# Sparse-attention decoder layer: VectorE's selection chain reordered, the early convolution cut into steps

**Trace summary.** The page is one execution under the profiler, slowest core; times in us unless marked ns, Lnnn a source line. Parts: engine busy times, 40 slices in busy tenths (PEclk is TensorE's granted clock), DMA queues, the critical chain, the costliest instruction groups (busy, mean ns, idle before and its releaser), DMA issues.

```text
span 1979.3 us, 32473 instructions; the slowest of 8 cores (1972.8 to 1979.3 us)
## 1 busy us (share of the span) xinstructions
PE 1908.9 (96%) x12066; PEld 1079.6 (55%) x12066; DVE 559.9 (28%) x1485; ACT 569.5 (29%) x972; POOL 280.5 (14%) x355
## 2 busy tenths in 40 slices
PE   4999999999999999899999999999999999999998
PEld 3444465575575576565445555555444444444687
DVE  5320013324333333534111333332111111111225
ACT  4421215655655655354212000011100001111013
POOL 1001112102112211112111111111111111111200
PEclk9999999999999999899999999999999999999999
DMA  9936625004214211345867777676767677676974
GB/s 230 228 43 68 65 35 52 11 13 44 23 23 44 23 23 23 44 44 54 96 71 79 74 77 77 73 80 72 76 74 84 71 78 76 74 81 87 241 104 150
DMA packets 242105, 147.57 MB, mean 75 GB/s; under 512 B 39456, under 2 KB 236448, under 8 KB 238752
## 3 DMA queue, kind: packets, MB, share of 16 engines
q0 software_dynamic: 235760, 110.17, 52.1%
q1 hardware_dynamic: 6192, 35.31, 5.4%
HBM read 247.24 MB, written 8.39 MB: 129 GB/s over the span
## 4 chain that ended last, share of the span: by engine, by line
PE 93%; DVE 3%; issue 2%; ACT 1%; POOL 0%; DMA 0%; DVEq 0%; SPq 0%; ACTq 0%; POOLq 0%
PE psum L386 92%; PE psum L397 1%; DVE sb_hT L822 1%; DMA sb_R<-xctx 0%; DVE sb_KV L986 0%; DVE sb_oc L905 0%; ACT sb_ex L714 0%; ACT sb_oc L707 0%; POOL sb_ex L1107 0%; DVE sb_R L813 0%; ACT sb_pT L728 0%; DVE sb_KV L983 0%; DVE sb_sm L901 0%; DVE sb_imp L912 0%; POOL sb_pT L1099 0%
## 5 line engine op out<-in xcount | busy, mean ns | idle before, releaser
L386 PE MATMUL psum<-sb_hT,sb_pan 128*128 128x512 bf16 (+2 forms) x4096 | 880.0, 365 | 9.9 <-DVE sb_hT L822 7.6
L386 PEld LDWEIGHTS psum<-sb_hT,sb_pan 128*128 128x128 bf16 x4096 | 399.3, 98 | 413.8 <-issue 19.9
L386 PE MATMUL psum<-sb_hT,sb_KV 128*128 128x512 bf16 (+2 forms) x2048 | 407.8, 360 | 0.0
L386 PE MATMUL psum<-sb_R,sb_KV 128*128 128x512 bf16 (+1 forms) x1328 | 320.4, 350 | 2.7 <-ACT sb_oc L707 1.1
L386 PEld LDWEIGHTS psum<-sb_hT,sb_KV 128*128 128x128 bf16 x2048 | 199.9, 98 | 200.9
L728 ACT ACTIVATE sb_pT<-psum 128x512 bf16<-128x512 f32 x392 | 233.5, 597 | 240.2 <-PE psum L386 239.4
L648 ACT ACTIVATE sb_KV<-psum,sb_cA 128x512 f32<-128x512 f32 (+2 forms) x144 | 92.4, 642 | 689.9 <-PE psum L386 689.8
L386 PE MATMUL psum<-sb_KV,sb_pT 128*128 128x129 bf16 x1728 | 170.8, 222 | 2.4 <-POOL sb_pT L1099 2.1
L386 PEld LDWEIGHTS psum<-sb_R,sb_KV 128*128 128x128 bf16 x1328 | 130.4, 98 | 71.2 <-issue 4.6
L386 PEld LDWEIGHTS psum<-sb_KV,sb_pT 128*128 128x128 bf16 x1728 | 133.1, 99 | 65.6 <-issue 6.0
L1090 POOL DMA_DIRECT2D sb_pan<-w_in x116 | 102.1, 887 | 445.0 <-PE psum L386 410.6
(11 more groups left out here) (108 smaller groups left out, 1078.2 us busy)
## 6 DMA issues: line engine op xcount, KB each, us to landing
sb_pan<-w_in POOLq DMA_DIRECT2D x82, 512.0 KB, 8.7
sb_KV<-w_in POOLq DMA_DIRECT2D x54, 512.0 KB, 10.0
sb_R<-xctx SPq DMA_DIRECT2D x8, 1024.0 KB, 8.3
sb_KV<-xctx SPq DMA_DIRECT2D x8, 1024.0 KB, 13.5
sb_pan<-w_in POOLq DMA_DIRECT2D x32, 256.0 KB, 6.5
sb_pan<-p_conv POOLq DMA_DIRECT2D x16, 512.0 KB, 9.0
sb_KV<-p_attn POOLq DMA_DIRECT2D x16, 512.0 KB, 9.0
sb_hT<-xctx SPq DMA_DIRECT2D x8, 1024.0 KB, 13.3
```

Of the source, the lines that this page charges most:

```text
L386: return pe.matmul(out, lhsT=lhsT, rhs=rhs, start=start, stop=stop, skip_group_check=True)
```

**Old kernel.**

- timed executions: 1979.87, 2292.5 and 2302.21 us (median 2292.5)
- the profiled execution's own time: 1980.92 us
- its span: 1979.3 us
- TensorE matmul, busy: 1908.9 us (96%)
- TensorE weight load, busy: 1079.6 us (55%)
- VectorE, busy: 559.9 us (28%)
- ScalarE, busy: 569.5 us (29%)
- GpSimd, busy: 280.5 us (14%)
- chain of work that ended last: TensorE 93%, VectorE 3%, issue 2%, ScalarE 1%

**Reference program.**

```python
o_cmp, p_cmp = compressed_attention(q, kcb, vcb)
idx = select_blocks(p_cmp, S)          # top 8 of 32 key blocks, by summed p_cmp
o_sel = selected_attention(q, kv(ks), kv(vs), idx)
o_win = window_attention(q, kv(kw), kv(vw))
o_attn = (gb[:, :, 0] * o_cmp + gb[:, :, 1] * o_sel + gb[:, :, 2] * o_win)

def short_conv(u, c_b, c_c, conv_w, conv_b):
    v = c_c * u
    y = conv(v, conv_w)                # 3 taps, each channel by itself
    return c_b * (y + conv_b)
...
return x + y @ w_o                     # then a final rmsnorm
```

**Patch.** In `chain`, the operations that lead to the mask come right after the reciprocal and the gate; the four scalings of compressed results (one for each head) become one operation on 128x512 with a broadcast factor, at the end. In a unit of eight items, compressed values are computed at its third item and not its second. The early convolution, before five operations in a row after the third `cc` chunk, does its first small one there and the other three one by one at the next three items. The convolution's bias is added in the first tap, in the early tiles and in the late ones, so one operation per tile is gone.

```diff
         def cmp_values_at(u, j):
-            return u < 31 and j == ((1 if n_items[u] == 8 else 4) if selects(u + 1) else n_items[u] - 3)
+            return u < 31 and j == ((2 if n_items[u] == 8 else 4) if selects(u + 1) else n_items[u] - 3)
...
+        conv_from = [it for it, (u, j) in enumerate(items) for i in filled(u, j) if chunks[i].seg == "cc" and chunks[i].ci == 2]
...
             def selection(u):
                 ps = ring_bank(("st", u))
-                pe.wait_ge(s_cch, chain0[u + 1])
+                pe.wait_ge(s_cch, chain0[u] + 11)
...
-                dve.wait_ge(s_cch, b + 3)
-                for h in range(4):
-                    acc = oc[:, par, h, 0:128]
-                    dve.tensor_scalar(out=acc, in0=acc, scalar1=gr[:, h:h + 1], scalar2=None,
-                                      op0=ALU.mult).then_inc(s_cch, 1)
-                if not selects(u):
-                    return
...
+                if selects(u):
...
+                    dve.tensor_scalar(out=selb[:, 0:32], in0=imp[:, 2, :], scalar1=-NEG, scalar2=NEG, op0=ALU.mult,
+                                      op1=ALU.add).then_inc(s_cch, 1)
+                dve.wait_ge(s_cch, chain0[u + 1] - 1)
+                dve.tensor_tensor(out=oc[:, par, :, 0:128], in0=oc[:, par, :, 0:128],
+                                  in1=gr.unsqueeze(2).to_broadcast([128, 4, 128]), op=ALU.mult).then_inc(s_cch, 1)
...
                 if br == 1:
-                    dve.wait_ge(s_cch, chain0[u] + 7)
+                    dve.wait_ge(s_cch, chain0[u + 1])
...
-                    dve.tensor_scalar(out=yv, in0=uv[:, :, 0:128], scalar1=cw(0), scalar2=None, op0=ALU.mult).then_inc(s_cv, 1)
-                    for k in (1, 2):
-                        dve.wait_ge(s_cv, cv_at[c.tile, k])
-                        dve.scalar_tensor_tensor(out=yv, in0=uv[:, :, k:k + 128], scalar=cw(k), in1=yv,
-                                                 op0=ALU.mult, op1=ALU.add).then_inc(s_cv, 1)
-                    dve.wait_ge(s_cv, cv_at[c.tile, 3])
-                    dve.tensor_scalar(out=yt, in0=yt, scalar1=cA[:, CA_CB + c.tile:CA_CB + c.tile + 1],
-                                      scalar2=None, op0=ALU.add).then_inc(s_cv, 1)
...
+            def conv_step(tile, k):
...
+                if k == 1:
+                    if tile >= 4:
+                        dve.wait_ge(s_cv, cv_at["z", tile - 4, 1])
+                    dve.tensor_scalar(out=yv, in0=uv[:, :, 0:128], scalar1=cw(0),
+                                      scalar2=cA[:, CA_CB + tile:CA_CB + tile + 1], op0=ALU.mult,
+                                      op1=ALU.add).then_inc(s_cv, 1)
+                else:
+                    dve.scalar_tensor_tensor(out=yv, in0=uv[:, :, k - 1:k + 127], scalar=cw(k - 1), in1=yv,
+                                             op0=ALU.mult, op1=ALU.add).then_inc(s_cv, 1)
...
             for it, (u, j) in enumerate(items):
+                for tile in range(2 * CONV_EARLY):
+                    if 1 <= it - conv_from[tile] <= 3:
+                        conv_step(tile, it - conv_from[tile])
                 for i in filled(u, j):
...
                         conv(i)
+                        if chunks[i].seg == "cc" and chunks[i].ci == 2:
+                            conv_step(chunks[i].tile, 0)
```

More of the change, by code:

```diff
@@ L352, in filled @@
             return [i for i, lo, hi in filling(u, j) if hi == 16]
+        conv_from = [it for it, (u, j) in enumerate(items) for i in filled(u, j) if chunks[i].seg == "cc" and chunks[i].ci == 2]
+        assert all(b - a > 3 for a, b in zip(conv_from, conv_from[1:]))
         ring = [("cs", 0), ("c0", 0), ("c1", 0), ("item", 0), ("item", 1)]
@@ L372, in build_program @@
         cut_at = {key: n + 1 for n, key in enumerate(cuts)}
-        chain0 = [0] + list(itertools.accumulate(15 if selects(u) else 7 for u in range(32)))
+        chain0 = [0] + list(itertools.accumulate(12 if selects(u) else 4 for u in range(32)))
         FN = 8
@@ L377, in build_program @@
         for c in chunks:
-            steps = [(c.tile, k) for k in range(5)] if c.seg == "cc" and c.ci == 2 else []
+            steps = [(c.tile, k) for k in range(4)] if c.seg == "cc" and c.ci == 2 else []
             steps += [("z", c.tile, c.ci)] * (c.seg == "zc")
@@ L901, in chain @@
                 dve.tensor_tensor(out=gr, in0=rd, in1=gsig[:, qt, 4 * g:4 * g + 4], op=ALU.mult).then_inc(s_cch, 1)
-                dve.wait_ge(s_cch, b + 3)
-                for h in range(4):
-                    acc = oc[:, par, h, 0:128]
-                    dve.tensor_scalar(out=acc, in0=acc, scalar1=gr[:, h:h + 1], scalar2=None,
-                                      op0=ALU.mult).then_inc(s_cch, 1)
-                if not selects(u):
-                    return
-                dve.tensor_tensor(out=impw, in0=impw,
-                                  in1=rd.unsqueeze(2).to_broadcast([128, 4, 32]), op=ALU.mult).then_inc(s_cch, 1)
@@ L911, in chain @@
[L911 to L930, removed]
+                if selects(u):
+                    dve.wait_ge(s_cch, b + 3)
+                    dve.tensor_tensor(out=impw, in0=impw,
+                                      in1=rd.unsqueeze(2).to_broadcast([128, 4, 32]), op=ALU.mult).then_inc(s_cch, 1)
+                    dve.wait_ge(s_cch, b + 4)
+                    dve.tensor_reduce(out=imp[:, 0, :], in_=impw.rearrange("p h j -> p j h"), axis=AX.X,
+                                      op=ALU.add).then_inc(s_cch, 1)
+                    dve.wait_ge(s_cch, b + 5)
+                    dve.tensor_tensor(out=imp[:, 1, :], in0=imp[:, 0, :], in1=F1e4[:, qt, :], op=ALU.max).then_inc(s_cch, 1)
+                    dve.wait_ge(s_cch, b + 6)
+                    dve.tensor_tensor(out=imp[:, 1, :], in0=imp[:, 1, :], in1=cvb[:, qt, :], op=ALU.mult).then_inc(s_cch, 1)
+                    dve.wait_ge(s_cch, b + 7)
+                    dve.tensor_tensor(out=imp[:, 1, :], in0=imp[:, 1, :], in1=cvbm1[:, qt, :], op=ALU.add).then_inc(s_cch, 1)
+                    dve.wait_ge(s_cch, b + 8)
+                    dve.max(out=top8[:], in_=imp[:, 1, :]).then_inc(s_cch, 1)
+                    dve.wait_ge(s_cch, b + 9)
+                    dve.scalar_tensor_tensor(out=imp[:, 2, :], in0=imp[:, 1, :], scalar=top8[:, 7:8], in1=cvb[:, qt, :],
+                                             op0=ALU.is_ge, op1=ALU.mult).then_inc(s_cch, 1)
+                    earlier = [v for v in range(u) if selects(v)]
+                    if earlier:
+                        dve.wait_ge(s_sc, ring_no["st", earlier[-1]] + 1)
+                    dve.wait_ge(s_cch, b + 10)
+                    dve.tensor_scalar(out=selb[:, 0:32], in0=imp[:, 2, :], scalar1=-NEG, scalar2=NEG, op0=ALU.mult,
+                                      op1=ALU.add).then_inc(s_cch, 1)
@@ L971, in conv @@
                                              op0=ALU.add, op1=ALU.mult).then_inc(s_ed, 1)
[L972 to L982, removed]
-                    dve.tensor_scalar(out=yv, in0=uv[:, :, 0:128], scalar1=cw(0), scalar2=None, op0=ALU.mult).then_inc(s_cv, 1)
-                    for k in (1, 2):
-                        dve.wait_ge(s_cv, cv_at[c.tile, k])
-                        dve.scalar_tensor_tensor(out=yv, in0=uv[:, :, k:k + 128], scalar=cw(k), in1=yv,
-                                                 op0=ALU.mult, op1=ALU.add).then_inc(s_cv, 1)
-                    dve.wait_ge(s_cv, cv_at[c.tile, 3])
-                    dve.tensor_scalar(out=yt, in0=yt, scalar1=cA[:, CA_CB + c.tile:CA_CB + c.tile + 1],
-                                      scalar2=None, op0=ALU.add).then_inc(s_cv, 1)
                 elif c.seg == "cb":
                     sl = yt[:, c.t0:c.t0 + 512]
-                    dve.wait_ge(s_cv, cv_at[c.tile, 4])
+                    dve.wait_ge(s_cv, cv_at[c.tile, 3])
                     dve.wait_ge(s_mm, mm_at[i])
@@ L1004, in dve_program @@
                 both_values(index["vv", tt, 0])
+            def conv_step(tile, k):
+                ut, yt = ub[tile % 2], yb[tile % 4]
+                cw = lambda k: cA[:, CA_CW + 3 * tile + k:CA_CW + 3 * tile + k + 1]
+                uv = ut.rearrange("p (s w) -> p s w", w=130)
+                yv = yt.rearrange("p (s w) -> p s w", w=128)
+                if k == 0:
+                    dve.wait_ge(s_ed, ed_at[index["cc", tile, 2]])
+                    dve.tensor_scalar(out=ut[:, 0:2], in0=ut[:, 0:2], scalar1=cA[:, CA_HV:CA_HV + 1], scalar2=None,
+                                      op0=ALU.mult).then_inc(s_cv, 1)
+                    return
+                dve.wait_ge(s_cv, cv_at[tile, k - 1])
+                if k == 1:
[7 more added lines that the diff above has]
+                                             op0=ALU.mult, op1=ALU.add).then_inc(s_cv, 1)
             chain(0)
             for it, (u, j) in enumerate(items):
+                for tile in range(2 * CONV_EARLY):
+                    if 1 <= it - conv_from[tile] <= 3:
```

(4 more changed lines are left out.)

**Predicted.** The kernel was taken as bound by TensorE, busy 96% of the span. Waits 8.5, compressed values 2.5 and clock 4 made 15 us at best, taken as 13: 1980 - 13 = 1967 us, range 1956 to 1979.

**Effect.** Run time went down by 0.52%.

Executions in which no die was held back took 1969.84 to 1970.31 us, beside 1979.87 to 1980.23 us of the kernel before: ratio 0.9948, 95% interval 0.9933 to 0.9963, some 10 us. (In other executions of either kernel one die was granted a lower clock, up to 2302.21 us; for that reason the medians over all of them, 2024.87 and 1970.18 us, say nothing of the change, and two executions of the kernel before beside the experiments, 2005.65 and 2008.81 us, are left out of the times and middles given there, while the ratios can count them.)

The account below looks back on a forecast made before the run.

Parts of the forecast that it names:

- the compressed values one item later: Eight-item units: drawing compressed values one item later hides about half of the GpSimd cut's 5.0 us waits, some 2.5 us.
- The waits for mask and results: TensorE's 6.8 us for the selection mask and 2.8 us for a unit's last results: 8.5 of 9.6 us go.
- The bias operations outside attention: Outside about 290 to 940 us VectorE has slack, so the bias operations dropped there bring nothing.
- Some returns as the next wait: Of 15 us at best, some returns as a wait for an exp or a bank, so 13 is taken.
- The rival of the prediction: Mask an item less, conv steps before every chain and finish: new waits, clock lost again, about 1988 us; no separate chance.
- The clock: After the 3.2 and 2.8 us pauses the granted clock fell, losing 5.1 us; without them about 4 us returns.
- The strongest way to the other side: About a microsecond of new wait in 4 units and at 12 steps, clock lost again: about 1988 us; no separate chance.

**Why the prediction was right in kind and too large in size.**

The forecast was 13 us off the 1980 us of an execution like the profiled one, so 1967 us; 10 us came, 1970.0 us (read against the median of 2292.5 us, the same number would be a fall of 14%, which no run shows and no term of the sum had). The main cause of the gain is TensorE's waits for VectorE's queue in the attention stage: for the selection mask 6.8 us and for a unit's last results 2.8 us, both zero after; the clock that had fallen behind the longest of them comes second. Two terms of the sum failed by their size: the compressed values one item later, put at 2.5 us, brought 0.2 us, and the new waits, for which 2 us were allowed, came to 3.0 us for one eviction alone. Two parts of the change make the gain, and each brings its own: with the new chain alone the kernel took 1974.9 to 1977.7 us, with the new convolution alone 1973.6 to 1975.1 us, beside 1979.4 to 1980.7 us before.

- **The waits for mask and results, 8.5 of 9.6 us forecast: right, all 9.6 went.** Three mask waits of 1.0 us, one in each of the first three groups, go with the chain alone; the 3.2 and 2.8 us in the fourth group go with the convolution's steps alone. With everything changed but the convolution in a row again, 2.0 and 2.5 us of them were back, and the time was 1972.5 to 1973.6 us. The order in VectorE's queue counts more than the work saved: without the row's bias operation these two waits were 2.0 and 2.5 us in place of the 2.7 and 3.0 us with the new chain alone (the compressed values' place differs too), and only the steps brought them to zero.
- **The bias operations outside attention, nothing forecast: right.** From the end of attention to the end of the kernel it took 1046.05 us before and 1046.07 us after, with VectorE busy 8.3 us less.
- **The compressed values one item later, 2.5 us forecast: mis-sized, 0.2 us net.** The step took half of the 5.0 us that TensorE waits for GpSimd's cut of the compressed scores, as if half of that line were touched. But three of its eight waits, of 1.1 us each, and one of 0.2 us stand at the start of a group, where nothing moved, and are there still (3.5 us in 4 waits). The four that moved were short, 0.3 to 0.4 us, and at each of their places TensorE now waits 0.2 to 0.4 us for ScalarE's copy of the compressed values. In the second group, before and then after:

```profile
PE psum L386 <- POOL sb_ex L1107: 0.4, 1, 0.4
```

```profile
PE psum L389 <- ACT sb_oc L710: 0.2, 1, 0.2
```

  Over the span the cut's waits fell by 1.5 us and the copy's rose by 1.3 us. No run moved the compressed values alone; but with the new chain alone and with the new convolution alone, where they stay, the two lines were 4.7 and 1.3 us, close to the 5.0 and 1.1 us before. A line that sums up eight waits, with a longest of 1.1, had to be taken apart by unit before half of it was credited.
- **"Some returns as the next wait", 2 us allowed: too little, and it had a place that could be named.** The 3.0 us wait for an eviction is made by the change itself: two taps of 1.28 us each, dealt out to the next items, land in front of an eviction in the queue of VectorE, together with `finish`. The rival of the prediction had this mechanism, but looked for it at `chain` and `finish`, and not at evictions. With the two taps put behind that eviction, the wait was 0.58 us (1.1 us in all) and the time 1966.3 to 1967.5 us: about 3 us of the gain that did not come lay there, in the wait and in the clock behind it. That this is the forecast's figure is luck: 9.6 us came there for 8.5, 0.2 for 2.5, and 0.8 went back for 2.
- **The clock, 4 us forecast for the two pauses of the fourth group: right in kind, 2.4 us came as a mean of the cores.** In the 40 us around the first early convolution the granted clock was 0.87 to 0.96 by core before and 0.96 to 1.00 after; the 3.0 us wait is what it still falls behind, to 0.76 over 7 us in the profiled core. With that wait gone it was 1.00 on all eight cores. In the profiled pair, core 4 before and core 6 after, TensorE's busy time in that group fell by 3.2 us.
- **The strongest way to the other side, 1988 us: did not happen.** No wait for the mask came back, although it has an item less in eight-item units.

Fewer waits (7.1 us, over mask, last results, cut, copy and eviction) and the clock regained around the early convolution (2.4 us) make 9.5 us of the 10 measured, and the same sum gives 4.8, 7.4, 7.9 and 12.8 us for the four other versions, which measured 4.7, 6.3, 7.6 and 13.2 us. The account is a rough one. It sets the waits of one core beside a mean clock of eight, and it leaves out the clock at the starts of the second, third and fourth group, where the waits of 1.1 us stand. With that clock counted in the same way the change gets 1.1 us more and the others 0.7 to 2.2 us more, which puts the sums 0.6 to 2.2 us above what was measured. Part of a regained clock comes back as a wait: with the convolution in a row, a core whose clock stayed at 1.00 waited 1.3 us for an eviction that a core at 0.91 did not wait for. So the waits are shown one by one, and the clock's share only to within about 2 us.

**What to carry to other kernels.**

On an engine that is 28% busy, the order of its queue can still cost TensorE time (here 9.6 us): look for the long operation that stands in front of a short one which another engine waits for, and move that, before saving work. When a long row is cut into steps, check what each step now stands in front of, evictions first; here dealing them out to the first three items gave back 3 of the 6 us that the row had cost. And credit a wait line only after it is split by place, with what would be waited for next.

**What the runs showed of the hardware.**

**Whether a pause lowers the clock differs by core.** With the convolution in a row, core 0 and core 2 ran the same program with the same two waits (2.0 and 2.4 to 2.5 us); core 2 was granted 0.91 over the 40 us around them, core 0 1.00. Both levels occurred: behind each of the two pauses core 2 was granted 0.50, which is 1.2 GHz (at 809 to 811 and at 822 to 823 us), core 0 had 2.4 GHz throughout. The Trainium skill (TensorE: Matmul & The Clock Gate, "Part 1: The HAM clock gate") says that when the clock changes is not tied to the kernel's start and so varies from run to run. In this case it is whether the clock falls at all that differs, between cores of one run, and no run shows why. The slowest of eight cores sets the time (spans 1971.0 and 1966.8 us), so a gain in clock is safe only where the pauses are gone, as around the early convolution with the steps further apart: 1.00 on all eight cores.

**Some VectorE operations ran longer beside GpSimd's work.** In the kernel before, the convolution's first tap (L983) took 753 ns at best and 1180 ns at worst; min, median and max, then first and last start:

```profile
L983 DVE TENSOR_SCALAR sb_KV<-sb_KV,sb_cA x16: 753/754/1180, 801.8 to 1383.5; 128x1024 f32<-128x1024 f32 x16
```

The timeline at its slowest, and at four scalings in front of a mask that TensorE waited for:

```profile
818.85 1.86 POOL L1090 DMA_DIRECT2D sb_pan<-w_in  x2 [9.94 <-PE psum L386]
819.06 1.18 DVE L983 TENSOR_SCALAR sb_KV<-sb_KV,sb_cA 128x1024 f32<-128x1024 f32 x1
```

```profile
345.48 1.25 DVE L905 TENSOR_SCALAR sb_oc<-sb_oc,sb_sm 128x128 f32<-128x128 f32 x4
345.81 0.64 POOL L1099 TENSOR_SCALAR_AFFINE_SELECT sb_pT<-sb_pT 128x512 bf16<-128x512 bf16 x1 [0.46 <-ACT sb_pT L728]
```

Both ran while GpSimd issued transfers or cut a tile; where it did neither, the four scalings took 0.87 us together. Of the sixteen first taps, the seven with no GpSimd work beside them all took 0.75 to 0.76 us; of the nine others four took 0.75 us as well, and five 0.87 to 1.18 us, each while GpSimd issued transfers. So it depends on more than the overlap, and no run took GpSimd's work away. The Trainium skill (Advanced Engine Details and Errata, "VectorE Performance Modes") says that VectorE's second SBUF port is shared with GpSimd and that the two block each other in the modes that use it; the rows agree in kind.

**One scaling with a broadcast factor cost 699 ns** for 512 columns; in the same trace an add of two f32 tensors of that width, without a broadcast and with bf16 output (L1053), took 693 ns. The Trainium skill (VectorE: DVE Perf Modes, "The TRN2 errata") gives 691 ns for an f32 add of two tensors of that width; the trace agrees within 8 ns, broadcast or not.
